# Float32 convolution slots, one to a tile of the preparation, and stream attention placed between the prompt's products

**Trace summary.** The page is one execution under the profiler, slowest core; times in us unless marked ns, Lnnn a source line. Parts: engine busy times, 40 slices in busy tenths (PEclk is TensorE's granted clock), DMA queues, the critical chain, the costliest instruction groups (busy, mean ns, idle before and its releaser), DMA issues.

```text
span 1570.6 us, 34374 instructions
## 1 busy us (share of the span) xinstructions
PE 1476.5 (94%) x13994; PEld 1399.3 (89%) x13994; DVE 814.1 (52%) x1216; ACT 453.7 (29%) x718; POOL 522.2 (33%) x342
## 2 busy tenths in 40 slices
PE   5999999999888899989999998799999999999997
PEld 5999999989767899976799996389999999999997
DVE  5489999864897766335533433447221112211248
ACT  4322222333572222313222213313332122211221
POOL 3455453014011000001455540135445344443542
PEclk9999999999999999999999999989999999999999
DMA  4222227223343101226231335511222222222223
GB/s 154 74 70 80 75 72 103 82 70 118 131 141 89 17 14 15 67 74 216 106 134 67 127 133 230 220 62 67 67 80 73 74 78 69 79 69 80 71 77 106
DMA packets 78239, 146.44 MB, mean 93 GB/s; under 512 B 43776, under 2 KB 48512, under 8 KB 75712
## 3 DMA queue, kind: packets, MB, share of 16 engines
q1 hardware_dynamic: 70928, 128.08, 25.5%
q0 software_dynamic: 4496, 16.78, 3.1%
q10 hardware_dynamic: 2720, 0.20, 0.1%
HBM read 127.97 MB, written 15.09 MB: 91 GB/s over the span
## 4 chain that ended last, share of the span: by engine, by line
PE 32%; issue 20%; POOL 10%; DVE 5%; ACT 2%; POOLq 0%; SPq 0%; DMA 0%; DVEq 0%; ACTq 0%
PE ps L443 13%; PE ps L554 12%; POOL wlo L421 8%; PE ps L362 2%; POOL hdl L2135 2%; PE ps L2362 1%; PE ps L2281 1%; PE ps L2371 0%; PE ps L2306 0%; ACT pex L1496 0%; DVE ht L2006 0%; PE ps L2419 0%; PE ps L2444 0%; DVE pex L1915 0%; DVE mx L1907 0%
## 5 line engine op out<-in xcount | busy, mean ns | idle before, releaser
L421 POOL TENSOR_TENSOR wlo<-raw,whi 128x1024 fp32r<-128x1024 f32 x141 | 362.2, 2569 | 473.0 <-ACT whi L410 472.7
L410 ACT ACTIVATE whi<-raw 128x1024 fp32r<-128x1024 f32 x149 | 157.1, 1055 | 289.2 <-PE ps L443 279.8
L443 PE MATMUL ps<-fnl,whi 128*128 128x320 f32 x704 | 160.7, 309 | 0.0
L443 PE MATMUL ps<-fnh,whi 128*128 128x320 f32 x704 | 160.5, 309 | 0.0
L443 PE MATMUL ps<-fnh,wlo 128*128 128x320 f32 x704 | 160.4, 309 | 0.0
L443 PE MATMUL ps<-xnl,whi 128*128 128x320 f32 x672 | 155.9, 313 | 4.2 <-POOL wlo L421 4.2
L443 PE MATMUL ps<-xnh,whi 128*128 128x320 f32 x672 | 154.3, 311 | 0.0
L443 PE MATMUL ps<-xnh,wlo 128*128 128x320 f32 x672 | 154.2, 311 | 0.0
L443 PEld LDWEIGHTS ps<-xnl,whi 128*128 128x128 f32 x672 | 113.5, 190 | 6.4 <-POOL wlo L421 4.7
L443 PEld LDWEIGHTS ps<-fnl,whi 128*128 128x128 f32 x704 | 117.7, 188 | 0.3
L443 PEld LDWEIGHTS ps<-fnh,wlo 128*128 128x128 f32 x704 | 117.8, 188 | 0.0
(11 more groups left out here) (378 smaller groups left out, 3081.2 us busy)
## 6 DMA issues: line engine op xcount, KB each, us to landing
raw<-in_slots SPq DMA_DIRECT2D x157, 512.0 KB, 3.5
mem_w<-in_slots POOLq DMA_DIRECT2D x16, 512.0 KB, 4.2
kc<-in_kc SPq DMA_DIRECT2D x4, 2048.0 KB, 9.4
vc<-in_vc SPq DMA_DIRECT2D x8, 1024.0 KB, 7.1
xin<-in_x SPq DMA_DIRECT2D x4, 640.0 KB, 7.4
tmp_g<-tmp POOLq DMA_DIRECT2D x8, 320.0 KB, 2.5
tmp_m<-pr POOLq DMA_DIRECT2D x8, 320.0 KB, 2.8
m1t<-tmp_m SPq DMA_DIRECT2D x1, 2560.0 KB, 13.6
```

Source lines behind the costliest of these rows:

```text
L410: nc.scalar.activation(whi[s][:].rearrange("p a b -> p (a b)"), raw[s][:], ACT.Copy).then_inc(S["w_hi"], 1)
L421: on.tensor_tensor(wlo[s][:].rearrange("p a b -> p (a b)"), raw[s][:], whi[s][:].rearrange("p a b -> p (a b)").bitcast(F32), ALU.subtract) ...
L443: last = nc.tensor.matmul(cut(ps[s], h, n), a[:, k, :], b[:, k, h * w:(h + 1) * w], start=(k == 0 and q == 0), stop=(k == k_tiles - 1 and ...
```

**Timings so far.**

| | us |
|---|---|
| measured time, median of 3 runs (1575.41 to 1578.76) | 1578.06 |
| profiled execution, its own time | 1572.33 |
| its span | 1570.6 |
| TensorE matmuls busy (PE), whole span | 1476.5 (94%) |
| VectorE busy (DVE) in 400 to 480 us, the tiles of the preparation | 73.5 of 80 |
| TensorE busy in the same stretch | 66.8 of 80 |
| TensorE busy in 1000 to 1020 us, in the streams' attention | 14.65 of 20 |
| the streams' groups busy on TensorE: scores L2371, turning L2381, products L2389, turning back L2399 | 7.7, 3.1, 9.4, 2.0 |
| granted clock, as a share of full speed, at 1000 to 1020 us, then 1020 to 1040 us | 1.00, 0.66 |

**Computes.**

```python
def _mixer(xn, conv_buf, shift_buf, wkv_state, p):
    ...
    c = _layernorm(c, p["ln_conv_g"], p["ln_conv_b"])
    conv_out = jax.nn.silu(c) @ p["w_o_conv"]
    ...
    merged = gates[..., :D_MODEL] * conv_out + gates[..., D_MODEL:] * rwkv_out

def _mem_kv(mem, g_mem, w_k_mem, w_v_mem):
    mn = _rms(mem, g_mem)
    mk = (mn @ w_k_mem).reshape(B, N_MEM, N_XHEADS, XHEAD_DIM)
    mv = (mn @ w_v_mem).reshape(B, N_MEM, N_XHEADS, XHEAD_DIM)

def _cross_attn(xn, mem_k, mem_v, w_q_x, w_o_x):
    q = (xn @ w_q_x).reshape(B, T, N_XHEADS, XHEAD_DIM)
    s = jnp.einsum('bthd,bmhd->bhtm', q, mem_k.astype(q.dtype)).astype(jnp.float32) * (XHEAD_DIM ** -0.5)
    pw = jax.nn.softmax(s, -1).astype(xn.dtype)
    o = jnp.einsum('bhtm,bmhd->bthd', pw, mem_v.astype(xn.dtype)).reshape(B, T, D_MODEL)
    return o @ w_o_x
```

**Change tried.** The convolution's eight slots are no longer split: the activations go into one float32 tile `cv`, the weights are loaded whole into two memory buffers, and each slot is 8 float32 matmuls in place of 24 fp32r ones. One slot goes to each tile of the preparation, slot 0 ahead of tile 0, and the memory slots go to tiles 1, 3, 5 and 7. The memory input and its first weights are issued during the gates. The sums for the convolution's normalisation stand later within a gate slot, and so does the last norm's sum in the first feed-forward slot. The last tile of the gate after the recurrence writes another PSUM buffer. The streams' scores, turns and products stand between the prompt's eight products, group 0's scores before the first of them, and the cached keys and values are issued on new conditions. The diff, cut to its core:

```diff
-        ch = at("ch", W_O + T20, [P, CT, NT], F32R)
-        cl = at("cl", B_O + T20 // 2, [P, CT, NT], F32R)
+        cv = at("cv", W_O + T20, [P, CT, NT])
...
+               for s, os in enumerate(((W_O + T20, W_O + T20 + T8), (W_O + 3 * T20, 0)))]
+        vcs.append(vcs[0])
+        vcs.append([vcs[1][0], at("vc3_1", A_O + 3 * T8 + T20 + T8, [P, 2, D])])
...
+        PRODUCT = order("o0", "o1", "o2", "V0", "o3", "X0", "o4", "o5", "V1", "o6", "X1", "o7", "V2", "X2", "V3", "X3")
+        PART = order("o0", "o1", "o2", "o3", "X0", "o4", "o5", "o6", "X1", "o7", "X2", "X3")
...
+        def memory_buffer(m):
+
+            return 2 + m % 2 if m < 4 else m % 4
+
         def memory_load(pool, m):
 
-            if m >= 4:
-                await_(pool, S["mem_done"], m - 3)
-            pool.dma_start(mem_w[m % 4][:], io["slots"][SLOTS["mk"][0] + m]).then_inc(mem_w_in[m % 4], 16)
+            n0, b = COUNT["conv"][0], memory_buffer(m)
+            if m < 2:
+                await_(pool, S["mm_done"], n0 + 2)
+            elif m in (4, 5):
+                await_(pool, S["mm_done"], n0 + m + 5)
+            else:
+                await_(pool, S["mem_done"], m - 1 if m < 4 else m - 3)
+            pool.dma_start(mem_w[b][:], io["slots"][SLOTS["mk"][0] + m]).then_inc(mem_w_in[b], 16)
...
+            load_slots(sp, COUNT["gate"][0] - 8, COUNT["gate"][0])
             load_slots(sp, COUNT["gate"][0], COUNT["conv"][0])
...
+            n0 = COUNT["conv"][0]
+
+            def conv_weights(c):
+                sp.wait_ge(S["mm_done"], n0 + c + 1 if c >= 2 else n0 + 1)
+                sp.dma_start(mem_w[c % 2][:, 0:DC], io["slots"][n0 + c][:, 0:DC]).then_inc(raw_in[c % 2], 16)
+
+            sp.wait_ge(S["w_lo"], n0)
+            for c in range(2):
+                conv_weights(c)
+            sp.wait_ge(S["lw_in"], 32)
             sp.wait_ge(S["pr_zero"], 6)
             for r in (0, 32):
                 sp.dma_start(spread_f[r:r + 16, :], io["erow"]).then_inc(S["lw_in"], 16)
-            load_slots(sp, COUNT["conv"][0], COUNT["orwkv"][0])
+            for c in range(2, DT):
+                conv_weights(c)
...
-            sp.wait_ge(S["o_ready"], DT)
+            sp.wait_ge(S["w_lo"], COUNT["ox"][0])
             cached_values(1)
-            sp.wait_ge(S["kc_used"], 1)
+            sp.wait_ge(S["sp_ready"], 5)
             sp.wait_ge(kc_in[1], 16)
             cached_keys(3)
-            for p in range(2, 4):
-                sp.wait_ge(S["vc_used"], p - 1)
-                cached_values(p)
+            sp.wait_ge(S["o_ready"], PRODUCT["V0"])
+            cached_values(2)
+            sp.wait_ge(S["o_ready"], PRODUCT["V1"])
+            load_slots(sp, COUNT["ox"][0], COUNT["ox"][0] + 2)
+            sp.wait_ge(S["o_ready"], PRODUCT["o7"])
+            cached_values(3)
...
                 nc.scalar.activation(p_L[s][:], p_L[s][:], ACT.Exp, scale=DECAY / 2).then_inc(S["e_ready"], 1)
-                if j < 3:
-                    conv_high(act, c0 + 2 * j + 2)
-                if j == 4:
-                    scaled_memory(range(4, DT))
-                if j > 4:
-                    memory_evict(act, j - 5, memory_bank(j - 5))
                 if j + 1 < DT:
                     low_rank(j + 1)
                     rate_factor(j + 1)
-                if j < 3:
-                    conv_high(act, c0 + 2 * j + 3)
-                if j == 3:
-                    scaled_memory(range(4))
+                if j in (2, 4, 6):
+                    memory_evict(act, j // 2 - 1, memory_bank(j // 2 - 1))
                 act.wait_ge(S["e_ready"], 4 * j + 3)
                 nc.scalar.activation(wcum[:, j, 0:NCH], p_e1[s][:, C - 1:SEQ:C], ACT.Copy)
...
+            stream_exp(0)
+            prompt_high(0)
+            stream_turned(0)
+            prompt_high(1)
+            prompt_high(2)
+            stream_exp(1)
+            stream_product(0)
+            prompt_high(3)
+            stream_high(0)
+            stream_turned(1)
+            prompt_high(4)
+            prompt_high(5)
+            stream_exp(2)
+            stream_product(1)
+            prompt_high(6)
+            stream_high(1)
+            stream_turned(2)
+            prompt_high(7)
+            stream_exp(3)
+            stream_product(2)
+            stream_high(2)
+            first_high(0)
+            stream_turned(3)
+            first_high(1)
+            stream_product(3)
+            stream_high(3)
...
             for j in range(CT):
-                dve.wait_ge(S["ch_ready"], j + 1)
-                nc.vector.scalar_tensor_tensor(out=acc[:, j, :], in0=up[:, j, 0:NT], scalar=1.0, in1=acc[:, j, :],
+                if j:
+                    dve.wait_ge(S["cs_ready"], j)
+                dve.wait_ge(S["ct_ready"], CT)
+                nc.vector.scalar_tensor_tensor(out=cv[:, j, :], in0=up[:, j, 0:NT], scalar=1.0, in1=acc[:, j, :],
                                                op0=ALU.add, op1=ALU.mult).then_inc(S["cs_ready"], 1)
...
                 done(nc.vector.scalar_tensor_tensor(out=p_kk[:], in0=kt[:, j, :], scalar=v1("k_k", j), in1=span(ps[0]),
                                                     op0=ALU.mult, op1=ALU.mult))
-                if 1 <= j <= 4:
-                    gated_conv(2 * j - 1)
-                    if j < 4:
-                        conv_low_weight(dve, n0 + 2 * j + 1)
+                if j:
+                    gated_conv(j)
...
-                if j < 4:
-                    gated_conv(2 * j)
+                if j == 0:
+                    gated_conv(0)
                 made(5)
                 done(nc.vector.tensor_tensor(kt[:, j, :], p_kf[s][:], p_L[s][:], ALU.mult))
                 dve.wait_ge(S["rn_ready"], 7)
@@ -2054,33 +2107,36 @@
                                           streams(pr[s], 1 + SEQ, 1 + TS, TS, 1)).then_inc(psum_free[s], 1)
             n0 = COUNT["gate"][0]
             pool.wait_ge(S["w_lo"], n0 + 9)
-            for lo, hi in ((0, 3), (3, 4)):
-                with pool.Fori(lo, hi) as i:
-                    for s in range(2):
-                        lo_part(pool, i, n0 + 8 + s + 1)
-                        await_(pool, psum_free[s], i + (n0 // 2 + 4 + 2))
-                        pool.dma_start(io["g2"][bass.ds(2 * i + s, 1), :, :].rearrange("a p n -> (a p) n"), tmp[s][:, 0:NT])\
-                            .then_inc(g2_out[s], 16)
-                if lo == 0:
+            for j in range(8):
+                s = j % 2
+                if j < 7:
+                    lo_part(pool, 0, n0 + 9 + j)
+                if j == 6:
                     await_(pool, S["cs_ready"], CT)
                     nc.gpsimd.memset(spread_f[:], 0.0).then_inc(S["pr_zero"], 1)
-                    await_(pool, S["lw_in"], 64)
-                    nc.gpsimd.tensor_copy(spread[:], spread_f[:]).then_inc(S["pr_zero"], 1)
+                    pool.wait_ge(S["w_lo"], n0 + 16)
+                    pool.dma_start(memg[:], io["mem"]).then_inc(S["mem_moved"], 16)
+                await_(pool, psum_free[s], (n0 + j) // 2 + 6)
+                pool.dma_start(io["g2"][j:j + 1, :, :].rearrange("a p n -> (a p) n"), tmp[s][:, 0:NT]).then_inc(g2_out[s], 16)
+            await_(pool, S["lw_in"], 64)
+            nc.gpsimd.tensor_copy(spread[:], spread_f[:]).then_inc(S["pr_zero"], 1)
+            memory_load(pool, 0)
+            memory_load(pool, 1)
             n0 = COUNT["conv"][0]
             for c in range(DT):
                 s = c % 2
-                if c == 6:
-                    pool.wait_ge(S["w_lo"], n0 + DT)
-                    pool.dma_start(memg[:], io["mem"]).then_inc(S["mem_moved"], 16)
                 await_(pool, psum_free[s], (n0 + c) // 2 + 2)
                 pool.dma_start(io["m1"][c:c + 1, :, :].rearrange("a p n -> (a p) n"), pr[s][:, 0:NT]).then_inc(m1_out[s], 16)
-                if c >= 6:
-                    memory_load(pool, 2 * (c - 6))
-                    memory_load(pool, 2 * (c - 6) + 1)
-            for m in range(8):
+                if c in (3, 5, 7):
+                    memory_store(pool, c // 2 - 1)
+                if c in (3, 5):
+                    memory_load(pool, c // 2 + 1)
+            memory_load(pool, 4)
+            memory_load(pool, 5)
+            for m in range(3, 8):
                 memory_store(pool, m)
-                if m < 6:
-                    memory_load(pool, m + 4)
+                if m < 7:
+                    memory_load(pool, m + 3)
...
@@ -2194,8 +2250,8 @@
                     last = nc.tensor.matmul(cut(ps[2], h), const("mean_c"), pr[1][:, h * HALF:(h + 1) * HALF], start=True, stop=True)
                 last.then_inc(S["var_ready"], 1)
 
-            dense(pe, "gate", xnh, xnl, part=(8, 2), inside=lambda s, k: conv_mean() if (s, k) == (0, 1) else None)
-            dense(pe, "gate", xnh, xnl, part=(10, 2), inside=lambda s, k: conv_variance() if (s, k) == (0, 4) else None)
```

(182 more changed lines are left out.)

76 lines of the change are left out of this document (33 added, 43 removed).

**Forecast.** TensorE, 94% busy, was taken to bound the kernel, with its idle time to be won. The terms 11.5 + 2 + 5.8 + 4 - 2 gave about 21 us less: 1557 us, range 1545 to 1569.

**After the run.** The edit saved 1.2% of the run time.

The changed kernel took 1558.2 us (median of 4 runs, 1554.73 to 1558.92) beside 1576.8 us (4 runs, 1575.41 to 1578.76) for the kernel before. The ratio is 0.9881 with a 95% interval of 0.9863 to 0.9898, that is 16.1 to 21.6 us less.

The account below looks back on a forecast made before the run.

Parts of the forecast that it names:

- The attention: Streams' attention between the prompt's products: only group 3's chain stays exposed, group 0's scores move into an earlier wait; gain 11 to 12 us.
- the forecast 38 us for the stage: From the prompt's first product to the first output slot: 38 us instead of 49.4, with packed work of 36 us not reached.
- The clock: After the streams' old chain the clock was 0.66; it may hold instead, for an estimated 2 us.
- The gates: In the gates, the 3.6 us wait for the convolution's mean and one 2.2 us wait for a low part should go.
- The two later waits: Waits of 2.7 us behind the recurrence and 2.1 us at the last norm should mostly go, about 4 us together.
- The preparation: Float32 convolution slots of at most 5.0 us add up to 10 us of TensorE work, partly hidden; 2 us slower.
- The slower case of about 1585 us: Float32 slots wholly on the path (10 us), in-order queues and late cached values stalling interleaved products some 15 us; chance 0.03 slower.

**Why the prediction was right in its time and wrong in a step.**

The prediction was 1557 us, 1545 to 1569; the kernel took 1558.2 us with 1576.8 before. The main causes are two: the streams' first group no longer goes through scores and softmax behind the prompt's products (with this start alone it was turned 13.8 us behind the first product, before 22.7), and the gates lost waits of TensorE and the low clock behind them (their row fell by 5.6 us on average). The attention alone, put into the kernel before, brought 8.2 to 17.2 us (1564.36 us with 1576.21), and the rest without it 6.6 to 13.7 us (1566.87 us with the same 1576.21). Point by point:

- **The attention, forecast at 11 to 12 us and 2 us of clock: right in size, wrong in its cause.** The prediction held that the kernel before took the chain of scores, softmax, turning and product four times, and that standing between the prompt's products would hide three of the four. The step that failed is this: the groups were already overlapped. The turnings of the first three stood 5.8 us apart, with waits of 0.34 and 0.57 us in such a period; only the fourth came 7.3 us behind the third. Exposed was only the start of group 0: 6.7 us between the last prompt product and its turning. With the streams put back behind the products, and the early start and the earlier transfers kept, the kernel took 1555.7 us, ratio 0.987 (0.9843 to 0.9897) against 0.9881 (0.9863 to 0.9898) for the whole change. That the size came out is partly luck: the forecast 38 us for the stage were 36 us of packed work and 2 of waits, and the changed stage has 35.8 us with 4.7 of waits in it, so about 31 us of work.
- **What brought it instead.** Moving group 0's scores and softmax ahead took the stage between first prompt product and first output slot from 49.4 to 44.6 us and the time down by 3.6 to 7.7 us; 5.4 us of what it opened went into waits for cached keys and values, issued too late for the quicker start. With the changed issue conditions, and half a buffer more for the values, the serial order reaches 41.1 us, and the place between the products makes it 35.8 (38.2 with the attention alone). Of these last 5.3 us 1.5 are a difference in waits for cached values (3.4 us in the serial order, 1.9 in the changed kernel). Over a longer stretch, up to the first down-projection, the order is worth about 2 us in the profiles (238.5 and 239.1 us interleaved, 240.7 us serial), since the output and feed-forward slots behind it took 3.0 us more in the changed kernel's profile than in the serial one; the times don't show it (1555.7 us serial, 1558.2 us interleaved).
- **The clock, forecast at 2 us behind the chain: about 1 us there, 2 us elsewhere.** The output slots behind the chain took 59.0 us before and 57.9 us after. The early scores also cut the wait ahead of the prompt's last turning from 3.7 to 1.8 us. Before, the granted clock was 0.66 over the 10 us in which the first products started, in the changed kernel 1.00, and the eight products' block shrank from 15.95 us to 14.0 us both in the serial run and with the early start alone. The Trainium skill, in "TensorE: Matmul & The Clock Gate", section "HAM oscillation — how this bites in real kernels", says that waits for data can throttle the array again, so that the next work starts slow; these rows agree, but not every wait does it: the one of 3.4 us ahead of group 0's turning left the clock at 1.00 in the profile of the kernel before and was followed by 0.50 with everything but the attention changed.
- **The gates, forecast at 5.8 us: right over several profiles, though not by plain removal.** From the first product on the normalised input to the first low-rank product the old gates took 314.3, 315.9 and 315.7 us in three profiles, the new ones 312.7, 307.4 and 308.9, 5.6 us less on average. The wait of 3.6 us for the mean went, but a wait of 2.6 us for split weights came right behind it, since in ScalarE's list the convolution's squares, which now ran at 343.9 us, stand ahead of the next high part. The wait of 2.2 us for a low part, at 388.5 us, went as forecast: GpSimd makes this part before, and no longer behind, a copy that waits for a transfer. With the two sums moved alone the row was 312.2 us and the time 0.9 to 4.4 us lower; the rest of the row's gain is read from traces and was not run apart. The clock helped: it was 0.83, 1.00 and 0.91 at 320 to 340, 340 to 360 and 380 to 400 us before, and 1.00, 0.91 and 1.00 after. The profile of the changed kernel that the result shows has a wait of 3.4 us ahead of the gates, where the same code elsewhere shows 1.2 us and the kernel before none: there ScalarE's high part waited 5.8 us for raw weights whose issue stands behind the convolution's stores in one list.
- **The two later waits, forecast at 4 us: nothing.** From the gate behind the recurrence to its output product 40.34 us became 40.38. The last tile's product no longer waits for its buffer, but the next product then waits 3.2 us for the same VectorE chain. The norm's sum no longer waits 2.1 us, and the next slot waits 2.4 us for its low part: 116.2 us from the first feed-forward slot to the first down-projection became 117.9 in this profile (with a clock of 0.83 in the 10 us behind that wait) and 116.4 in the two others with the sum moved. A wait on a chain that sets the end moved and did not shrink.
- **The preparation, forecast 2 us slower: 2.3 us slower in the two profiles, but not safely.** A float32 slot measured 4.6 us, below the 5.0 us assumed, against 3.8 us as fp32r products, and only the second slot, at the lower clock, took 6.2 to 7.0. The old preparation took 78.2, 79.7, 84.0 and 84.0 us in four profiles, the new one 80.5, 79.8 and 79.8. Its cost is not more than the old one's own spread.

Together, by means of the profiles, the gates (5.6 us), the attention through the first feed-forward slots (251.9 to 238.8 us, 13.1 us) and the preparation (81.5 to 80.0 us, 1.5 us) make about 20 us, inside the measured 16.1 to 21.6. The agreement is rough: the recurrence, which isn't in the sum, took 235.1 to 238.3 us in four profiles with its old code. The slower case of about 1585 us that the prediction named doesn't come out of its own terms: 1578 us with the 10 and 15 us added and the gates' 5.8 and the later waits' 4 us taken off is about 1593. So a sum can be right while its largest term has the wrong reason: the idle time in the stage was real, and the change filled it, but at its start and not between the groups.

**What to carry to other kernels.**

Before putting one chain between another's products, take the period of its repeats from the timeline: where it is already nearly the sum of its work, only the first start and the last end can be won, and an earlier start, with its transfers, may win most of it. The Trainium skill advises, in "Perfetto Trace Analysis", section "Optimization Strategy", that interleaving regimes (stretches limited by different engines) may help, and to start the dependencies behind a gap sooner. Here the second half of that brought the gain (44.6 us instead of 49.4 for the start alone) and the interleaving about 2 us in the profiles, which the times don't show. When a start moves forward, its transfers must move with it, and a wait at the end of an unchanged chain only moves to the next instruction.

**What the runs showed of the hardware that was not expected.**

A wait can cost more than its length where the clock falls with it. In the gates, in stretches of 20 us, one with a wait of 3.6 us had a mean granted clock of 0.83, one with a wait of 2.8 us (the sums moved, nothing else) 0.91; with a wait of 2.6 us it was 0.91 in the changed kernel and 1.00 in the kernel with everything but the attention, so the same wait doesn't always bring the clock down.

Executions of unchanged code differ by several us in one stage: the old preparation took 78.2 us in one profile and 84.0 us in two others, with a granted clock of 0.82 and 0.83 at 400 to 420 us in the longer ones and 1.00 there in the short one. A difference of 2 us in one stage of two profiles says little alone.
